# Gathering the expert rows of the last stage's first two tiles in two steps

**Trace summary.** How to read it: one execution, slowest core, us unless ns; L and a number is a source line. 1 busy time by engine, 2 the same in 40 slices (tenths; PEclk the granted TensorE clock), 3 DMA queues, 4 the chain that set the end, 5 groups by cost and what they waited for, 6 DMA issues and landing times. The chain is left out here.

```text
span 1933.7 us, 26372 instructions
## 1 busy us (share of the span) xinstructions
PE 1846.9 (96%) x9524; PEld 1512.5 (78%) x9524; DVE 1124.6 (58%) x1389; ACT 838.4 (43%) x1017; POOL 203.9 (11%) x235
## 2 busy tenths in 40 slices
PE   6999999999899999999999998899999999999698
PEld 5888888876677777777888886688888888888586
DVE  5344333343344454435445435789988998988674
ACT  4223000010343443434222213677778777877442
POOL 1000212120000000001322001200000000000320
PEclk9999999999899999999999998899999999999899
DMA  9656110169779765496334427699999999998852
GB/s 340 233 179 258 60 71 35 71 239 336 284 268 331 242 212 206 177 390 229 122 139 157 172 108 316 251 387 402 398 391 392 405 396 400 398 403 336 282 195 77
DMA packets 122270, 497.32 MB, mean 257 GB/s; under 512 B 17872, under 2 KB 33752, under 8 KB 99416
## 3 DMA queue, kind: packets, MB, share of 16 engines
q1 hardware_dynamic: 111360, 469.24, 65.0%
q0 software_dynamic: 7200, 18.88, 2.8%
q10 hardware_dynamic: 3640, 8.26, 1.1%
HBM read 411.53 MB, written 92.14 MB: 260 GB/s over the span
## 5 line engine op out<-in xcount | busy, mean ns | idle before, releaser
L2667 DVE TENSOR_TENSOR expert_w_rounded<-arena,expert_w_rounded 128x2048 fp32r<-128x2048 f32 x126 | 283.1, 2288 | 33.6 <-ACT expert_w_rounded L2602 31.6
L162 PE MATMUL psum<-expert_w_rounded,expert_x_rounded 128*128 128x512 f32 x640 | 249.4, 390 | 0.0
L2602 ACT ACTIVATE expert_w_rounded<-arena 128x2048 fp32r<-128x2048 f32 x126 | 233.9, 1911 | 0.5 <-ACT arena L2321 0.5
L161 PE MATMUL psum<-expert_w_rounded,expert_x_rounded 128*128 128x512 f32 x504 | 202.0, 401 | 0.0
L163 PE MATMUL psum<-expert_w_rounded,expert_x_rounded 128*128 128x512 f32 x504 | 197.0, 391 | 0.0
L161 PE MATMUL psum<-host_w_rounded,host_x_rounded 128*128 128x512 f32 x432 | 176.2, 408 | 10.6 <-DMA host_x_rounded<-hx_scratch 6.4
L162 PE MATMUL psum<-host_w_rounded,host_x_rounded 128*128 128x512 f32 x432 | 170.1, 394 | 0.0
L163 PE MATMUL psum<-host_w_rounded,host_x_rounded 128*128 128x512 f32 x432 | 170.0, 394 | 0.0
L162 PEld LDWEIGHTS psum<-expert_w_rounded,expert_x_rounded 128*128 128x128 f32 x640 | 120.4, 188 | 23.2
L1333 DVE SCALAR_TENSOR_TENSOR arena<-psum,arena 128x640 f32<-128x640 f32 (+4 forms) x64 | 41.8, 652 | 158.6 <-PE psum L1506 158.6
L2602 ACT ACTIVATE first_gate_rounded<-arena 128x2048 fp32r<-128x2048 f32 x64 | 119.0, 1916 | 1.4 <-DMA arena<-w_down_e 1.4
(11 more groups left out here) (318 smaller groups left out, 3819.8 us busy)
## 6 DMA issues: line engine op xcount, KB each, us to landing
arena<-w_gate_e SPq DMA_DIRECT2D x32, 2048.0 KB, 17.4
arena<-w_up_e SPq DMA_DIRECT2D x32, 2048.0 KB, 17.3
arena<-w_down_e SPq DMA_DIRECT2D x32, 2048.0 KB, 15.9
host_x_rounded<-hx_scratch SPq DMA_DIRECT2D x54, 1024.0 KB, 5.8
y_scratch<-arena SPq DMA_DIRECT2D x49, 512.0 KB, 13.2
z_scratch<-arena SPq DMA_DIRECT2D x54, 256.0 KB, 5.8
arena<-w_in SPq DMA_DIRECT2D x6, 2048.0 KB, 10.8
arena<-x_all SPq DMA_DIRECT2D x18, 512.0 KB, 5.8
```

Source lines behind the costliest of these rows:

```text
L161: nc.tensor.matmul(out, x_hi, w_hi, start=first, stop=False)
L162: nc.tensor.matmul(out, x_hi, w_lo, start=False, stop=False)
L2602: nc.scalar.activation(c.exact(his[0 if last_down(n, e) else n][:, half, :]), halves[b][n][:, half, :], ACT.Copy).then_inc(*w_hi_ready[n].inc)
L2667: nc.vector.tensor_tensor(c.exact(raw), raw, c.high(his[0 if last_down(n, e) else n][:, half, :]), ALU.subtract).then_inc(*w_lo_ready[n].inc)
```

**Starting point.**

| what | value |
|---|---|
| time, median of 3 runs | 1940.83 us (1939.28 to 1942.43) |
| span of the profiled execution, first to last instruction | 1933.7 us (its own time is not listed apart from the three runs) |
| TensorE busy | 1846.9 us, 96% of the span |
| VectorE, ScalarE, POOL busy | 58%, 43%, 11% |
| mean granted TensorE clock | 0.984 |
| DMA | 260 GB/s over the span |

**Computes.**

```python
x = x + merge_out(attention, retention, ...)
# mixture: each token goes to its two best experts
h = rmsnorm(x, g_ffn)
g = ragged_dot(xs, w_gate, sizes); u = ragged_dot(xs, w_up, sizes)
y = ragged_dot(silu(g) * u, w_down, sizes)
x = x + sum over the token's two experts of weight * y
# the last stage
e = (p @ w_ple_proj) * sigmoid(rmsnorm(x, g_ple) @ w_ple_gate)
out = rmsnorm(x + e, final_norm_g)
```

**Modification.** The gathers of tiles 0 and 1 are split by destination row. A table `early_places` is set to 65536 for every index that lies below row 3840 (experts 0 to 29) and 0 elsewhere; `late_places` is the index plus that, so that indices of experts 0 to 29 fall out of bounds. During the last expert (after the stores of experts 28 and 29 have landed and expert 31's up product is done) POOL gathers with the plain indices from rows 0 to 3839 only; indices beyond are skipped. In the last stage the gathers of tiles 0 and 1 use `late_places` and wait for the early ones as well. For this `y1` and `y2` move to the room of the rounded up weights, `x2` to the room of the rounded down weights, and one weight buffer of `stage_g` moves.

```diff
+EARLY = (NE - 2) * P
...
+    c.late_places, c.early_places = (keep.take(TOP, 2).bitcast(I32) for _ in range(2))
...
+        self.y1, self.y2 = c.at(R2 + 12 * 1024, 2, D), c.at(R2 + 14 * 1024, 2, D)
+        self.early_in = [c.nc.alloc_semaphore(f"h_early_in{t}") for t in range(2)]
...
         with pool.Fori(0, (NE - 2) // 2) as i:
             for b in range(2):
                 gather(i * 2 + (2 + b), b)
+        nc.gpsimd.tensor_scalar(c.early_places, c.places[:, :, 0:2], float(EARLY), NOWHERE, ALU.is_lt, ALU.mult).then_inc(c.ids_ready, 1)
+        pool.wait_ge(c.ids_ready, 2)
+        nc.gpsimd.tensor_tensor(c.late_places, c.places[:, :, 0:2], c.early_places, ALU.add).then_inc(c.ids_ready, 1)
+        pool.wait_ge(c.ids_ready, 3)
+        pool.wait_ge(*y_stored(NE - 4, 0))
+        pool.wait_ge(*y_stored(NE - 3, 1))
+        pool.wait_ge(*up_done(NE - 1))
+        for t in range(2):
+            for k, dst in enumerate((L.y1, L.y2)):
+                nc.gpsimd.indirect_dma_start(dst[:, t, :], None, c.y[0:EARLY], bass.IndirectOffsetOnAxis(ap=c.places[:, k, t:t + 1], axis=0),
+                    bounds_check=EARLY - 1, oob_is_err=False).then_inc(L.early_in[t], 16)
...
-    w = [c.at(R2 + (8 + 4 * n) * 1024, KD, DE) if n < 2 else c.at(R2 + (8 + 4 * n) * 1024, KE, D) for n in range(3)]
+    w = [c.at(R2 + 8 * 1024, KD, DE), c.at(R1 + 20 * 1024, KD, DE), c.at(R2 + 16 * 1024, KE, D)]
...
-    room = Room(c, R1 + 20 * 1024, KV + 8 * 1024)
-    y1, y2 = room.take(2, D), room.take(2, D)
+    room = Room(c, R1 + 20 * 1024, R2 + 12 * 1024)
+    y1, y2 = L.y1, L.y2
...
-    x2, x2a, unused = room.take(4, D), room.take(D), room.take(D)
+    x2a, unused = room.take(D), room.take(D)
+    x2 = c.at(R2 + 16 * 1024, 4, D)
...
             for k, (dst, sig) in enumerate(((y1, y1_in), (y2, y2_in))):
-                nc.gpsimd.indirect_dma_start(dst[:, b, :], None, c.y, bass.IndirectOffsetOnAxis(
-                    ap=c.places[:, k, t:t + 1], axis=0)).then_inc(*sig.inc(b))
+                if t < 2:
+                    pool.wait_ge(L.early_in[t], 16 * TOP)
+                    nc.gpsimd.indirect_dma_start(dst[:, b, :], None, c.y, bass.IndirectOffsetOnAxis(ap=c.late_places[:, k, t:t + 1], axis=0),
+                        bounds_check=NBLK * P - 1, oob_is_err=False).then_inc(*sig.inc(b))
+                else:
+                    nc.gpsimd.indirect_dma_start(dst[:, b, :], None, c.y, bass.IndirectOffsetOnAxis(
+                        ap=c.places[:, k, t:t + 1], axis=0)).then_inc(*sig.inc(b))
```

**Estimate beforehand.** TensorE waits on a chain through the norm-gain load, ScalarE roundings, last store and the first tile's two gathers. The second gather landing at 1808.3 instead of 1809.56 gains 1.3 us: 1939.5 us, range 1937.0 to 1942.7.

**After the run.** Run time stayed within half a per cent, up by 0.26%.

The changed kernel takes 1944.37 us, the kernel before 1940.74 (medians of 20 executions each): a ratio of 1.0026 with a 95% interval of 1.0019 to 1.0033, so it is slower by 0.26%, 3.6 us. The forecast was 1939.5 us, 1937.0 to 1942.7.

What follows compares the result with a forecast made beforehand.

Steps and rivals of the forecast that it cites:

- When the early gathers start: On POOL, after expert 29's store: issued at 1779.40 plus the longest landing of 17.4 us, estimated 1796.8 us.
- How long POOL works on them: POOL on the four early gathers: 1.36 us each, 5.4 us in all, free at about 1803.0 to 1803.5.
- When the early gathers land: Early gathers read while the last store (3.03 us) is under way: may cost it a microsecond, hidden by the same wait.
- What the late gathers save: First tile's late gathers: landing in 2 to 3 us instead of 5.59, second at about 1808.3, 1.3 us gained.
- The other side: Early gathers and last stores share engines badly: store 2 us later, late gathers 5 us, near 1943.5 us; slower 0.06.

**Why the prediction was wrong.**

The prediction said: the early gathers run unseen while the last store is under way, the late ones then start a microsecond later than the whole ones did and land in 2 to 3 us instead of 5.6, so the kernel wins about 1.3 us. It was slower by 3.6 us, a side that had been given a chance of 0.06.

**The main cause.** The late gathers may only be issued when the early gathers of the first tile have landed, and these landed last. In the changed kernel's trace the last expert's store landed at 1806.1 us, and POOL could have gone on at about 1806.8 by the 0.74 us that it takes to wake up; the early pair landed at 1811.91, and the first late gather was issued at 1812.78, 6 us later. From the issue of the last expert's down weights to the first tile's sum it took 40.50 us instead of 36.85, and that difference of 3.65 us is the measured loss of 3.6. The first late gather's issue, 34.91 us behind that of the down weights (28.51 for the first gather before), adds up from 21.84 to the first early gather, 3.34 from it to the second, 8.86 for that one to land and 0.87 to wake POOL. With the early gathers and the wait for them left out and the late ones kept (the rows of experts 0 to 29 are then missing for these two tiles), the same stretch took 35.75 us and the time was 0.06% under the kernel before (its interval holds 0), so the early gathers cost 4.75 us of that stretch and the late ones give back 1.1. With both steps undone and the buffers left in their new rooms the time was within 0.03% of before and the stretch took 36.73 us: the layout has no part in it that can be measured.

**When the early gathers start: nearly right.** They were to wait for expert 29's store, which queues behind the load of the gate matrix. That store took 15.6 us to land, from 1783.14, and the first early gather began at 1799.71, 21.8 us behind the issue of expert 31's down weights, against an estimate of 23.4 (1796.8 + 0.7 - 1774.1). The 17.4 us in that estimate were another transfer's; the store itself took 15.9 in the kernel before.

**How long POOL works on them: mis-sized.** The prediction took 1.36 us from one gather to the next, 5.4 us for four. It was 9.8 us (1799.71 to 1809.47). The 1.36 came from a gather that began 0.2 us before one of VectorE's roundings ended; the early ones all began earlier in one of VectorE's four roundings, which read two inputs from SBUF and take 2.29 us each. Each gather ended 0.87 to 0.96 us behind the end of the rounding in which it began (these end at 1801.78, 1803.99, 1806.40 and 1808.60; the gathers at 1802.75, 1804.86, 1807.27 and 1809.47). With the roundings held back until POOL had begun, the first two gathers took 1.09 and 1.00 us and the two that still began under VectorE 1.91 and 1.90. I estimate that this term alone would have held the first late gather until about 1809.9 us (1809.47 and the 0.47 us from POOL's last early gather to its next one when the row loads were held back), 3 of the 6 us; but with the first tile alone gathered early POOL was free at 1806.46 and still waited 7.75 us for the landing, so it is not what decided. The Trainium skill, "GPSIMD Engine Reference", section Key points, says that GpSimd shares its SBUF interfaces with VectorE, with contention for VectorE instructions of two SBUF inputs; this trace agrees, by those numbers.

**When the early gathers land: the step that failed.** The prediction put their cost at a microsecond on the last store, "hidden by the same wait", and had no term for their own landing, though the diff makes POOL wait for it. Its own rows would have shown it: a second early gather at 1797.5 + 1.36 that takes 5.59 us, as a whole one did, lands at 1804.5, and with POOL's wake-up the late gathers start some 2 us later than the 1803.0 to 1803.5 that it took, which is more than the gain. In the changed kernel the first tile's pair took until 1811.91: 8.9 us from the issue of the second gather, where a whole gather had taken 5.6. It shared the DMA engines with the last store and with three loads of rows issued right behind it, 2 MB in all: the DMA share was 0.97 from 1803 to 1808 us and 1.03 from there to 1812. The idle stretch just ahead, a share of 0.09 from 1801 to 1803, was missed, as POOL was held on the first gather until 1802.75 and its queue moved no packet before 1804.5. With only the first tile gathered early, which halves what is read early, it took 8.7 us and the time was 0.26% over before, as in the changed kernel; so the second tile's early gathers are not the cause. With the three loads held back until the pair had landed, the pair landed 2.8 us sooner behind the last store's issue (6.7 us instead of 9.6). The Trainium skill, "DMA: Bandwidth & Descriptors", section on queues, rings and completion order, says that each DMA engine takes turns between the queues that have work; the longer landings here agree.

**Why none of the three shifts helped.** The stretch has little DMA time to spare: in the kernel before, the DMA share was 0.98, 1.03, 0.93, 0.62 and 0.90 in the five stretches of 5 us from 1779 on. Its one gap, from 1794 to 1804, is about 2.4 us of idle DMA time, at the 406 to 419 GB/s of the full stretches room for about 1 MB by my estimate; the early gathers read 1.97 MB (18.89 MB on POOL's queue with them, 16.92 without). Each shift took time from something else on the path. With expert 29's store issued ahead of the gate matrix, the early gathers had landed before the last store was issued, but the load that ends with the final norm's gain took 19.2 us instead of 15.2 and the last store was issued 5 us later: 0.22% over before. With VectorE held back, they met the last store, which took 6.2 us instead of 3.7, so that the first tile's sum still stood 2.9 us later than in the kernel before, although the early pair landed no later than that store did; the wait is thus not the whole price, the early traffic has one without it (one execution). With the row loads held back, those stood in front of the late gathers, which took 8.5 us to land: 0.36% over before. Which placement, if any, would leave the 1.1 us standing stays open, and no run kept the early gathers and left out the wait alone.

**What the late gathers save: right in kind, too large.** A landing of 2 to 3 us was forecast, and the first late gather of the changed kernel took 2.88 us, when the row loads were done. But issued right behind the last store, beside the row loads, it took 4.4 us against 5.3 for a whole gather. The forecast followed the second gather only, which it put at 3.5 us from its issue (1.0 on POOL and 2.5 to land) and which took 3.6 there; what then set the time was the first one's landing and VectorE's two sums of 1.3 us, and the gain on the first tile's sum was 1.1 us.

**The other side: near by luck.** The stated way to lose was a late store and late gathers of 5 us, at 1943.5 us. The time was near (1944.4), the mechanism another: the store came 0.7 us late and the late gathers were quick; what was late was their issue.

**What to carry to other kernels.**

When a transfer is split so that most of it runs early, the late part waits for the early part as well as for its own data: put the landing of the early part into the sum as a term of its own, with all that shares the DMA engines at that time, and not only its issue. Where the stretch before the wait is full of loads that are themselves on the path, moving bytes into it moves the cost; first look for a gap in the DMA share, and price the late part alone to see what there is to win (here 1.1 us of 1940).

**What the runs showed of the hardware.**

A gather's few rows do not make it quick by themselves. The same late gathers, 4 KB rows of two experts, landed 3.0 us after their issue with both queues drained (only the first tile gathered early), 4.4 us beside row loads that were still under way, and 8.5 us when 1.5 MB was issued on the other queue from 0.9 us ahead of them on.

A gather that POOL began while VectorE was running an instruction with two SBUF inputs ended 0.87 to 0.96 us behind the end of that instruction in each of the changed kernel's four early gathers, whether that end was 1 or 2 us away, and took 1.0 us with VectorE idle. One that began 0.04 us before such an instruction, with VectorE held back, also took 1.0 us.
